# Output projection in three rounded products, and three branch blocks filled beside the page loop

## The diff under test

Five instead of eight feature blocks of branch A are filled in the key norm and attention ticks, three fill blocks per key norm tick and six per attention tick; the last three feature blocks go to the page steps. The order of page loads among the weight steps is computed from the schedule. The output runs as three rounded products; ScalarE and VectorE split the merged rows and the output weights, the first four weight blocks during the last merge and the other four while the output is added to x.

```diff
@@ -169,9 +169,10 @@
 
 IN_MLSTM = Schedule(0, FILL_A, [5] * 16 + [12, 12, 8, 8, 8])
 FOX_AT = 8
-IN_FOX = Schedule(FILL_A, FILL_C, [8] * FOX_AT + [8] * 16 + [0])
+FOX_END = FILL_A + 20
+IN_FOX = Schedule(FILL_A, FOX_END, [3] * FOX_AT + [6] * 16 + [0])
 SAMPLE_PRE, SAMPLE_MID = 0, 1 + PAGES
-IN_SAMPLE = Schedule(FILL_C, FILL_B, [6] + [5] * 8 + [10] + [6] * 8 + [5, 6] * 8)
+IN_SAMPLE = Schedule(FOX_END, FILL_B, [8] + [8] * 8 + [12] + [8] * 8 + [7, 7, 7, 8] * 4)
 
 
 LAST_MERGE = Schedule(FILL_B, FILL_L, [2 * KD, sum(FILL_BLOCKS[FILL_B:]) - 2 * KD])
@@ -182,6 +183,7 @@
 JOBS += [(name, i) for name in ("qkc", "vc", "oc") for i in range(4)]
 JOBS += [("qk", i) for i in range(8)] + [("vb", i) for i in range(4)]
 JOBS += [("merge", i) for i in range(3 * KD)]
+JOBS += [("out", i) for i in range(8)]
 JOB = {job: i for i, job in enumerate(JOBS)}
 LAST_GATE = max(u for u, (what, _, _) in enumerate(FILLS) if what.startswith("gate"))
 
@@ -205,6 +207,24 @@
 
 def quad_tick(n):
     return 1 + n + (n >= PAGES)
+
+
+MERGES = [f"{b}{i}" for b in "acb" for i in range(KD // 2)]
+
+
+def quads_ahead(name):
+
+
+    s = MERGES.index(name)
+    if s < 2:
+        return 0
+    last = FILL_A + 8 * (s - 1) - 1
+    if last < FOX_END:
+        return 1
+    if last >= FILL_B:
+        return 4 * PAGES
+    tick = max(i for i, group in enumerate(IN_SAMPLE.blocks) if any(u == last for u, _ in group))
+    return min(4 * PAGES, sum(n < 3 or quad_tick(n - 3) <= tick for n in range(4 * PAGES)))
 
 
 def drained_by_act(u):
@@ -418,6 +438,10 @@
                         vc=[over(f"w_hi_vc{i}", o_g + 4096 + 1024 * i, 1024) for i in range(4)],
                         vb=[over(f"w_hi_vb{i}", o, 1024) for i, o in enumerate((o_k + 1280, o_g, o_g + 1024))]
                         + [WHM[0]])
+        OUT_HI = [over(f"w_hi_out{i}", o, 1024) for i, o in
+                  enumerate([o_s + 1024 * i for i in range(4)] + [o_p, o_p + 1024, o_g, o_g + 1024])]
+        MTH = over("merged_hi", o_tv, KD, T)
+        MTL = over("merged_lo", o_m, KD, T)
         WFH = over("wfi_hi", o_r - T, KD, 44)
 
         G = ctx.enter_context(nc.psum_tensor("g", [P, 4, 512], F32))
@@ -442,6 +466,8 @@
                 return None, WFI[:, :, :], WFH[:, :, :], WFL[:, :, :]
             if kind == "qk":
                 name, o, hi = ("qb", "kb")[i // 4], None, WHM[i % 2]
+            elif kind == "out":
+                name, o, hi = f"out{i // 4}", None, OUT_HI[i]
             elif kind == "merge":
                 name, o, hi = f"{'acb'[i // KD]}{i % KD // 2}", i % 2 * UP_BLOCK, WHM[(i + 1) % 2]
             else:
@@ -552,6 +578,8 @@
         s_fd = sem("half_unit_read_by_dve")
         s_xs = sem("x_stored")
         s_xr = [sem("x_loaded0"), sem("x_loaded1")]
+        s_mth = sem("merged_hi_done")
+        s_mtl = sem("merged_lo_done")
         s_mh = sem("mixer_weights_hi")
         s_ml = sem("mixer_weights_split")
         s_ks = sem("sample_fox_keys_done")
@@ -690,21 +718,18 @@
                     sp.wait_ge(s_quad, QUADS * l + max(n - 2, 0))
                     load_quad(sp, l, n, range(share(n)), s_pgs[n % 3])
 
+            asked = 0
             for i, (stage, what) in enumerate(STREAM):
                 if stage == "mix":
                     l, name = what
                     if name == "a2":
                         sp.wait_ge(s_table, 16)
                         sp.wait_ge(s_outa, 16 * (11 * l + 8))
-                        quads(l, 0, 1)
-                    if name == "c2":
-                        quads(l, 1, 12)
-                    if name == "c3":
-                        quads(l, 12, 20)
-                    if name == "b0":
-                        quads(l, 20, 28)
-                    if name == "b1":
-                        quads(l, 28, QUADS)
+                    if name in MERGES:
+                        quads(l, asked, quads_ahead(name))
+                        asked = quads_ahead(name)
+                    if name == "out0":
+                        quads(l, asked, QUADS)
                     if name == "out1":
                         sp.wait_ge(s_xs, 128 * (l + 1))
                         sp.wait_ge(s_fill, FILL_L * l + LAST_GATE + 1)
@@ -935,10 +960,10 @@
                 while turned:
                     features(turned.pop())
 
-            def thirds(o, hi, lo, k, h, begin, end):
+            def thirds(o, hi, lo, k, h, begin, end, of=(HH, HX)):
 
                 cols = slice(h * HALF, (h + 1) * HALF)
-                for i, (w, x) in enumerate(((hi, HH), (hi, HX), (lo, HH))):
+                for i, (w, x) in enumerate(((hi, of[0]), (hi, of[1]), (lo, of[0]))):
                     last = mm(o, w, x[:, k, cols], begin and i == 0, end and i == 2)
                 return last
 
@@ -1312,13 +1337,16 @@
                 turn_back(1)
                 pe.wait_ge(s_ybs, 2 * (l + 1))
                 fill(l, LAST_MERGE, 1)
-                pe.wait_ge(s_m, 2 * KD * (l + 1))
-                apart(pe)
-                for i in range(OUT_STEPS):
-                    s = weights(l, f"out{i}")
-                    w = W[s][:, :].rearrange("p (k n) -> p k n", k=KD)
-                    for b in range(4):
-                        product(unit(), [w[:, k, b * P:(b + 1) * P] for k in range(KD)], lambda k: MT[:, k, :])
+                for i in range(KD):
+                    p = unit()
+                    hi, lo = split_in(l, ("out", i))
+                    for k in range(KD):
+                        if i == 0:
+                            pe.wait_ge(s_mtl, KD * l + k + 1)
+                        for h in range(2):
+                            last = thirds(G[:, 2 * p + h, 0:HALF], hi[:, k, :], lo[:, k, :], k, h, k == 0, k == KD - 1,
+                                          of=(MTH, MTL))
+                    last.then_inc(s_unit, 1)
                 norm_sums(ada_before(l, 1))
                 norm_roots(3 * l + 2, ada_before(l, 1))
                 ffn(l, 1)
@@ -1361,10 +1389,11 @@
                 outs.n += 1
                 ac.dma_start(dst, src).then_inc(s_outa, 16)
 
-            def squares():
+            def squares(l=0, then={}):
                 for k in range(KD):
                     wait(t["xup"])
                     ac.activation(H[:, k, :], X[:, k, :], ACT.Square).then_inc(s_sq, 1)
+                    hi_part(l, *then.get(k, ()))
 
             def roots(n):
 
@@ -1409,7 +1438,7 @@
                     split()
 
                 if l or f:
-                    squares()
+                    squares(l, {k: [("out", 4 + k)] for k in range(4)} if f else {})
                 first_splits()
                 if l or f:
                     roots(3 * l + 2 * f)
@@ -1700,8 +1729,19 @@
                 read(l, IN_SAMPLE.early[-1])
 
                 ac.wait_ge(s_outa, outs.value())
-                for tick in range(3):
-                    read(l, LAST_MERGE.early[tick] + LAST_MERGE.late[tick])
+                def merged_hi(m):
+                    ac.wait_ge(s_m, 2 * KD * l + 2 * m + 2)
+                    ac.activation(MTH[:, m, :], MT[:, m, :], ACT.Copy).then_inc(s_mth, 1)
+
+                for u in range(FILL_B, FILL_L):
+                    what, m, h = FILLS[u]
+                    read(l, [u])
+                    if what.startswith("gate") and h == 0 and m:
+                        merged_hi(m - 1)
+                        if m == KD - 1:
+                            hi_part(l, ("out", 0), ("out", 1))
+                merged_hi(KD - 1)
+                hi_part(l, ("out", 2), ("out", 3))
                 un.take(KD)
                 ffn(l, 1)
             ac.wait_ge(s_outa, outs.value())
@@ -1884,6 +1924,7 @@
                     link(last)
 
             def add_to_x(gate, l):
+
                 for i in range(KD // 2):
                     for j in range(2):
                         p = mine()
@@ -1891,6 +1932,8 @@
                             ve.wait_ge(s_xr[i // 2], 16 * (l + 1))
                         add_block(X[:, bass.ds(i * 2 + j, 1), :].rearrange("p a n -> p (a n)"),
                                   MOD[:, bass.ds(i * 2 + (gate + j), 1), :].rearrange("p a n -> p (a n)"), p, j, True)
+                        if i < 2:
+                            lo_part(l, ("out", 4 + 2 * i + j))
 
             ve.memset(EPSC[:, 0:1], EPS)
             ve.memset(EPSC[:, 1:2], DB * EPS)
@@ -2204,8 +2247,19 @@
                 masked(1)
                 read(IN_SAMPLE.early[-1])
                 own(1)
-                for tick in range(3):
-                    read(LAST_MERGE.early[tick] + LAST_MERGE.late[tick])
+                def merged_lo(m):
+                    ve.wait_ge(s_mth, KD * l + m + 1)
+                    ve.tensor_tensor(MTL[:, m, :], MT[:, m, :], MTH[:, m, :], ALU.subtract).then_inc(s_mtl, 1)
+
+                for u in range(FILL_B, FILL_L):
+                    what, m, h = FILLS[u]
+                    read([u])
+                    if what.startswith("branch") and h == 1 and m:
```

(5 more changed lines are left out.)

## The program it belongs to

```python
def merge_branches(ys, gates, w_branch, w_out):
    m = gates[:, :, 0] * (ys[0] @ w_branch[0])
    for nb in range(1, N_BRANCH):
        m = m + gates[:, :, nb] * (ys[nb] @ w_branch[nb])
    return m @ w_out

x = x + mod[:, 1, 2][:, None] * merge_branches((ya, yb, yc), gates, w_branch, w_out)
```

## Baseline

| | us |
|---|---|
| median of 3 runs | 3345.3 (3343.66 to 3348.36) |
| the profiled execution | 3348.05 |
| its span in the trace | 3346.4 |
| TensorE busy | 3163.2 (95%) |
| VectorE busy | 1156.1 (35%) |
| ScalarE busy | 788.9 (24%) |

### Its profile

How to read it: one execution, slowest core, us unless ns; L and a number is a source line. 1 busy time by engine, 2 the same in 40 slices (tenths; PEclk the granted TensorE clock), 3 DMA queues, 4 the chain that set the end, 5 groups by cost and what they waited for, 6 DMA issues and landing times.

```text
span 3346.4 us, 53662 instructions
## 1 busy us (share of the span) xinstructions
PE 3163.2 (95%) x23262; PEld 2806.8 (84%) x23262; DVE 1156.1 (35%) x2021; ACT 788.9 (24%) x1170; POOL 138.7 (4%) x269
## 2 busy tenths in 40 slices
PE   5999998989999998999989999899899999999998
PEld 4999997857776787999979999787577768789998
DVE  3332334244432214333343323332443322243333
ACT  2221214222331112212222112242223311122121
POOL 0000000000302000000000000000003120000000
PEclk8999999988999999999989999998899999999999
DMA  5344431201348432232313433412012583322211
GB/s 234 141 168 170 152 141 52 84 23 42 94 131 270 148 114 76 102 151 101 114 76 126 160 143 124 168 52 89 26 60 74 165 287 102 117 76 83 92 70 75
DMA packets 117724, 390.80 MB, mean 117 GB/s; under 512 B 12672, under 2 KB 63200, under 8 KB 99184
## 3 DMA queue, kind: packets, MB, share of 16 engines
q1 hardware_dynamic: 99456, 338.36, 28.2%
q0 software_dynamic: 14432, 34.09, 3.0%
q10 hardware_dynamic: 3600, 14.91, 1.1%
HBM read 373.62 MB, written 13.69 MB: 116 GB/s over the span
## 4 chain that ended last, share of the span: by engine, by line
PE 86%; DVE 6%; DMA 3%; ACT 2%; issue 1%; SPq 1%; ACTq 0%; DVEq 0%
PE g L800 76%; PE q L800 5%; PE tb L800 5%; DMA w<-in_w_up 1%; DVE area L1763 1%; DMA area<-in_cache_v 1%; DMA area<-in_w_ada 1%; DVE area L1764 1%; DVE area L2017 1%; DVE h_lo L1775 1%; PE tb L803 0%; DMA area<-in_cache_k 0%; ACT w_hi L1393 0%; ACT h L1367 0%; DVE w_lo L1822 0%
## 5 line engine op out<-in xcount | busy, mean ns | idle before, releaser
L800 PE MATMUL g<-h_hi,w_hi 128*128 128x272 f32 x2816 | 593.2, 292 | 36.8 <-DVE h_lo L1775 23.9
L800 PE MATMUL g<-h_hi,w_lo 128*128 128x272 f32 x2816 | 586.2, 289 | 0.0
L800 PE MATMUL g<-h_lo,w_hi 128*128 128x272 f32 x2816 | 583.5, 288 | 0.0
L1393 ACT ACTIVATE w_hi<-w 128x1024 fp32r<-128x1024 f32 (+2 forms) x240 | 274.2, 1144 | 1253.7 <-PE g L800 931.7
L800 PEld LDWEIGHTS g<-h_hi,w_hi 128*128 128x128 f32 x2816 | 446.0, 191 | 57.9 <-issue 30.0
L1822 DVE TENSOR_TENSOR w_lo<-w,w_hi 128x1024 fp32r<-128x1024 f32 (+2 forms) x240 | 319.4, 1332 | 503.4 <-ACT w_hi L1393 500.0
L800 PEld LDWEIGHTS g<-h_lo,w_hi 128*128 128x128 f32 x2816 | 445.0, 189 | 0.0
L800 PEld LDWEIGHTS g<-h_hi,w_lo 128*128 128x128 f32 x2816 | 444.0, 190 | 0.0
L800 PE MATMUL g<-h_hi,w_rest 128*128 128x272 f32 x1152 | 338.0, 293 | 0.0
L800 PE MATMUL g<-area,w 128*128 128x272 f32 x1280 | 307.6, 395 | 3.4 <-DVE area L2097 2.6
L800 PE MATMUL g<-acts_hi,w_hi 128*128 128x272 f32 x1408 | 293.9, 290 | 0.0
(11 more groups left out here) (270 smaller groups left out, 3812.4 us busy)
## 6 DMA issues: line engine op xcount, KB each, us to landing
w<-in_w_up SPq DMA_DIRECT2D x44, 2048.0 KB, 7.8
w<-in_w_ada SPq DMA_DIRECT2D x32, 2048.0 KB, 7.7
w<-in_w_in SPq DMA_DIRECT2D x16, 2048.0 KB, 7.7
w<-in_w_down SPq DMA_DIRECT2D x16, 1536.0 KB, 7.0
w<-in_w_gate SPq DMA_DIRECT2D x48, 512.0 KB, 5.4
w<-in_w_down SPq DMA_DIRECT2D x16, 1280.0 KB, 5.6
area<-in_cache_k SPq DMA_DIRECT2D x72, 256.0 KB, 4.4
area<-in_cache_v SPq DMA_DIRECT2D x72, 256.0 KB, 4.1
```

What stands on the lines that cost most here:

```text
L800: return pe.matmul(o, a, b, start=start, stop=stop, skip_group_check=True, **kw)
L1393: ac.activation(WH[i % 2][:, 0:n], W[place][:, o:o + n], ACT.Copy).then_inc(s_wh, 1)
```

## Timing with the edit

About level: a run takes 0.47% less time than it did.

The changed kernel takes 3330.31 us (median of 8 runs, 3323.55 to 3332.87), the kernel before on the same chip 3344.66 us (median of 8). The ratio is 0.9953, with a 95% interval of 0.994 to 0.9965: faster, by 14 us, less than half of the 33 us that were forecast, and just outside the range, which ended at 3330 us.

What follows compares the result with a forecast made beforehand. TensorE was taken to bound every stage the change touches. Per layer, 11.5 us from the output plus 8 from pages less 3 in attention, 2 x (11.5 + 8 - 3) = 33 us, gave 3312 us, between 3298 and 3330.

Steps and rivals of the forecast that it cites:

- the softmax chain shows through: Attention stage: with six fill blocks a tick and three per key norm tick, 3 us a layer given back, an estimate.
- TensorE bounds these stages: Every stage the change touches: TensorE busy 58.92 us with layer 0's output product and nearly all of attention and pages.
- moving work saves only idle time: The 72 moved fill blocks, 29.3 us of TensorE work a layer: moving them saves nothing by itself; only idle time counts.
- The page stage: Page stage, 978 to 1130 us: TensorE idles 11.4 us; with work spread over it, 8 us a layer back, clock included.
- The output: Output product: 384 rounded products at 0.127 us, 48.7 us, in place of 128 float32 products; gain about 11.5 us a layer.
- hides behind the earlier k blocks: Start of the output: the wait of about 1.3 us for the last branch sum is hidden by earlier k blocks.
- VectorE's room: New splits of weights and merged rows: they go to ScalarE and VectorE, which have room.
- The way in which the forecast saw the time end on the slower side: Thinner ticks expose 1 us more in each of 24 ticks, pages give nothing: 31 us more, 3376 us; slower 0.04.

## Afterwards

### Why the forecast was half right

**The main cause.** The 14 us come from the output: with it alone the kernel took 3332.22 us, 0.9955 of the time before, where the whole change has 0.9953. The new schedule of fill blocks and page loads was expected to gain 5 us a layer (8 from the pages, 3 given back in attention). Alone it gained almost nothing (0.14% of the time, interval 0.01 to 0.26%), as VectorE came to operands that had not landed yet. In attention tick 9 VectorE runs a scan over the past forget values, which 64 loads from GpSimd's queue bring in. With less fill work it stood ready for the scan at 910.5 us, where the scan had run at 937.4. The loads still landed only at 921 us: their row starts at the head of the key norm ticks (843.6 us in both kernels) and takes some 77 us, most of it in steps of 1.13 us. VectorE stood 10.5 us and behind it TensorE 10.8 us, and a low clock after the pause cost some 6 us more; in layer 1 TensorE stood 11.7 us. With only the scans of the changed kernel moved three ticks later it took 3296.69 us, 1.55% under the kernel before instead of 0.47%. The cause is shown, not argued.

**The step that failed.** The forecast said that in the thinner ticks "the softmax chain shows through: 3 us a layer given back, an estimate". What was given back was another wait, five times as long: the late loads cost 16.2 us in layer 0 and 18.0 us in layer 1 (the key norm and attention stage took 120.6 and 122.4 us, and 104.4 us in both with the scans later). The softmax chain itself costs only 1.3 us a layer more (5.5 against 2.9 us of waits in the whole kernel once the scans lie later). The forecast looked at work inside a tick and not at what reaches the stage from another queue at its own pace. The trace before had both numbers: last load issued at 918.36 us, scan at 937.4 us, so a slack of about 17 us with 1.8 us for the landing, in a stage from which 29 us of work was taken.

**That TensorE bounds these stages, and that moving work saves only idle time,** was right. It also made the loss: a stage filled with TensorE work hides late data, and taking the fill out uncovers it.

**The page stage** was forecast to give back 8 us a layer, which was too low. The moved work is 29.3 us by the prices of its products, and the stage grew by 15.6 us in layer 0, so 13.7 us came back: 8.9 us of idle time, and the rest with the clock, which rose from 0.97 to 1.00. That the time still came within 1 us of the forecast range of 3298 to 3330 us is in part luck: this gain made up for some of the loss in attention.

**The output** was priced well: 384 rounded products at 0.127 us, 48.7 us, against 48.45 to 51.21 in layer 0 of the runs, depending on the clock. But the wait for the last branch sum, of which the forecast said that it "hides behind the earlier k blocks", gave way to a longer one: TensorE stood 3.0 us ahead of the output, before the change 1.3 us. The merged rows' rests did come block by block; the weight rests of the first two output blocks lay behind the last branch sum in VectorE's order. For VectorE's room the forecast went by rows of the stages ahead of the last merge. There was room in the merge too (26.0 us busy of 71.8), but that said nothing about when VectorE would do them. Gain 7.3 us a layer instead of 11.5; with these rests written ahead of the last branch sum it was 60.3 - 49.1 = 11.2 us.

**The sum,** layer 0 in us:

| stage | forecast | measured | with the scans later |
|---|---|---|---|
| key norm and attention | 29.3 less, 3 given back: -26.3 | -15.8 | -32.0 |
| pages | 29.3 more, 8 gained: +21.3 | +15.6 | +15.6 |
| last merge and output | -11.5 | -7.4 | -6.1 |
| sum | -16.5 | -7.6 | -22.5 |

With the scans later the attention stage loses more than the moved 29.3 us, as two waits of 1.2 us in the key norm ticks also went and the stage's clock rose from 0.99 to 1.00. The way in which the forecast saw the time end on the slower side, a further 1 us of softmax chain exposed in every tick, did not happen in any run.

### What to carry to other kernels

Before filler work is taken out of a stage, list what arrives in that stage at a pace which the stage's work does not set (loads from another queue, above all), and compare each one's slack with the time by which its user moves forward. An in-order engine spreads one late operand to all that stands behind it, and the engine that is finally idle names only the last link: follow the wait back until a DMA or an engine that was busy ends the search. And room on an engine is not enough for new work: where it stands in that engine's order decides whether the next stage waits.

### What the runs showed of the hardware

The 64 loads of 4 KB from GpSimd's queue came at a median step of 1.13 us in both kernels (0.50 us of issue, 0.63 us between), each landing in 1.8 us at the median. Eight of the 63 steps after the change were longer, up to 2.37 us, so the row ran from 843.6 to 919.3 us, 1.20 us a step in the mean. The Trainium skill, page "DMA: Bandwidth & Descriptors", section "SWDGE vs HWDGE vs iDMA", says that for transfers issued from GpSimd software on that engine computes the descriptors, while the queues of SyncE and ScalarE have hardware for it. The trace is in line with that, as the step was 1.13 us both while TensorE worked and while it stood still; but the kernel also reads a page number into a register before each load, and no run here separates the two or issues these loads from another queue.

A pause of TensorE can cost more than its length. After 10.8 us the granted clock, 1.00 before, was 0.50 over the next 8.2 us and had a mean of 0.67 over 19.4 us, a mix of 1.2 and 2.4 GHz. After the same 3.02 us ahead of the output, the output took 48.45, 49.98 and 51.21 us in layer 0 of three kernels (the output alone, the change, the scans later), as 0, 15 and 26 of its steps took 0.226 us instead of 0.126. In layer 1 of the same three it took 49.98, 49.76 and 48.45 us, so the difference does not belong to the kernel. The Trainium skill, page "TensorE: Matmul & The Clock Gate", Part 1, says that the array's clock is throttled by default, that activity releases it, and that the number of slow matmuls at a start varies from run to run; the six outputs agree.
